# Interleaving two norm chains and shifting one product by a level in the delta-rule part of an eight-core decoder step

**Profiler page.** One profiled execution on the slowest core, in us unless ns is written; L12 is line 12 of the kernel. 1 busy time (PEld: TensorE's weight loads), 2 busy tenths in 40 slices (PEclk: granted clock), 3 DMA queues, 4 the chain that ended last, 5 costly groups with the idle time before them and its releaser, 6 DMA issues.

```text
span 12749.2 us, 226999 instructions; the slowest of 8 cores (12560.6 to 12749.2 us)
## 1 busy us (share of the span) xinstructions
PE 7828.6 (61%) x84624; PEld 6825.2 (54%) x84624; DVE 5035.4 (39%) x20224; ACT 4915.8 (39%) x20819; POOL 140.1 (1%) x200
## 2 busy tenths in 40 slices
PE   3667673774675576554756667367567567655555
PEld 2556563663564465544756656256456456544455
DVE  2333332552553354443323333145345445544322
ACT  2344442442443344553034444244334334445311
POOL 0000000000000000000000000000000000000000
PEclk6677775775676676766867777567667667666667
DMA  5230309006305301013421020530650360001222
GB/s 129 20 30 7 33 11 19 6 7 22 6 3 24 8 3 19 14 30 58 103 44 24 13 34 4 26 6 3 19 13 3 19 13 3 16 17 30 36 67 70
DMA packets 1078990, 320.72 MB, mean 25 GB/s; under 512 B 812510, under 2 KB 1039198, under 8 KB 1073502
## 3 DMA queue, kind: packets, MB, share of 16 engines
q1 hardware_dynamic: 942142, 215.82, 19.6%
q0 software_dynamic: 135744, 90.39, 6.0%
HBM read 287.97 MB, written 108.52 MB: 31 GB/s over the span
## 4 chain that ended last, share of the span: by engine, by line
PE 50%; ACT 18%; DMA 12%; DVE 12%; issue 4%; SPq 3%; another core or an unknown queue 1%; ACTq 0%; POOL 0%; DVEq 0%; POOLq 0%
PE pb L111 50%; DMA ue_s<-sconv 5%; SPq L223 3%; DMA op_y<-yTs 2%; ACT yf_ez@00_100_142 L111 1%; ACT yf_ez@10_133_175 L111 1%; DMA sa_x<-xp 1%; ACT pCb L111 1%; DMA on<-sA 1%; ACT dt.float_18@00_149_191 L111 1%; DVE pCs L111 1%; DMA oS<-sA 1%; ACT yf_rstd@10_132_174 L111 1%; ACT yf_rstd@00_99_141 L111 1%; DMA wo<-w_out 1%
## 5 line engine op out<-in xcount | busy, mean ns | idle before, releaser
L111 PE MATMUL pb<-xnT,wblk 128*128 128x128 bf16 (+1 forms) x40320 | 3000.5, 249 | 915.0 <-ACT )_dt.float_2@00_74_116 L111 244.8
L111 PEld LDWEIGHTS pb<-xnT,wblk 128*128 128x128 bf16 x40320 | 2903.7, 117 | 1007.4 <-ACT )_dt.float_2@00_74_116 L111 265.6
L111 PE MATMUL pb<-xnT,wg 128*1 128x128 bf16 (+1 forms) x13824 | 851.3, 219 | 111.2 <-issue 58.8
L111 PEld LDWEIGHTS pb<-xnT,wg 128*1 128x1 bf16 x13824 | 763.4, 85 | 162.8 <-issue 67.7
L111 PE MATMUL pb<-op_y,wo 128*128 128x128 bf16 (+1 forms) x9216 | 591.0, 234 | 318.4 <-DMA op_y<-yTs 219.6
L111 PEld LDWEIGHTS pb<-op_y,wo 128*128 128x128 bf16 x9216 | 585.3, 107 | 327.8 <-issue 315.6
L111 ACT COPY dt.float_18@00_149_191<-pb 128x128 f32<-128x128 f32 (+1 forms) x618 | 161.8, 262 | 944.1 <-PE pb L111 937.5
L111 DVE TENSOR_SCALAR _dt.bfloat_0@00_89_131<-pb,)_dt.float_0@00_88_130 128x128 bf16<-128x128 f32 x108 | 37.7, 349 | 1133.8 <-PE pb L111 973.5
L111 DVE TENSOR_TENSOR xT<-op_xo,pb 128x128 f32<-128x128 f32 (+1 forms) x576 | 162.3, 282 | 730.5 <-PE pb L111 724.1
L111 ACT ACTIVATE fx_sq<-xT 128x2048 bf16<-128x2048 f32 (+1 forms) x54 | 98.6, 1826 | 898.2 <-DVE xT L111 897.7
L111 ACT ACTIVATE )_dt.float_4@00_86_128<-pb 128x128 f32<-128x128 f32 x108 | 29.4, 272 | 1077.2 <-PE pb L111 1076.7
(11 more groups left out here) (519 smaller groups left out, 18896.9 us busy)
## 6 DMA issues: line engine op xcount, KB each, us to landing
wblk<-w_in POOLq DMA_DIRECT2D x140, 512.0 KB, 9.9
xres<-xT SPq DMA_DIRECT2D x34, 1024.0 KB, 5.7
op_xo<-xres SPq DMA_DIRECT2D x34, 1024.0 KB, 9.6
op_y<-yTs SPq DMA_DIRECT2D x34, 512.0 KB, 7.3
sa_x<-xp SPq DMA_DIRECT2D x16, 1024.0 KB, 8.3
wo<-w_out POOLq DMA_DIRECT2D x8, 2048.0 KB, 29.7
yp<-sa_x SPq DMA_DIRECT2D x16, 1024.0 KB, 5.0
oC<-sA SPq DMA_DIRECT2D x12, 1024.0 KB
```

The lines of the kernel that those rows point to most:

```text
L111: self.op(eng, lambda e: getattr(e, meth)(**args), reads, writes)
```

**Starting point.**

| what | value |
|---|---|
| time, median of 2 runs | 12711.07 us (12696.97 to 12725.16) |
| the profiled execution | 12750.84 us, its span 12749.2 us on core 0 |
| spans of the eight cores | 12560.6 to 12749.2 us |
| PE, PE weight load | 7828.6 us (61%), 6825.2 us (54%) |
| DVE, ACT | 5035.4 us (39%), 4915.8 us (39%) |
| mean granted PE clock, core 0 | 0.693 of full speed |
| chain that ended last | PE 50%, ACT 18%, DMA 12%, DVE 12% |

**Task.**

```python
qb = _l2norm(heads(conv[..., :W_B], H_B)) * (HEAD_DIM ** -0.5)
kb = _l2norm(heads(conv[..., W_B:2 * W_B], H_B))      # _l2norm: x * rsqrt(sum(x*x) + EPS)
...
A = jnp.where(strict, bc[..., None] * decay * jnp.einsum('nbhtd,nbhsd->nbhts', kc, kc), 0.0)
M = A + jnp.eye(c, dtype=A.dtype)
rhs = jnp.concatenate([bc[..., None] * vc, (bc * jnp.exp(G))[..., None] * kc], axis=-1)
sol = lax.linalg.triangular_solve(M, rhs, left_side=True, lower=True)
```

**Change tried.** The q and k norms are recorded as two chains that are issued in turn, each with its own buffers, in place of one after the other in shared ones. In the squaring loop, level n multiplies X by the power of level n-1, and the last product comes after the loop; A, B and X have two buffers each. In the convolution, the product with the gate is written over the gate's buffer. The number of instructions is unchanged.

```diff
-                c_ = T2(f"b_cs{i}")
-                TT(c_[:, :c], cv[:, :c], ex[:, :c], ALU.mult)
-                cs[i] = c_
+                TT(ex[:, :c], cv[:, :c], ex[:, :c], ALU.mult)
+                cs[i] = ex
...
-        for i in range(2):
-            sq = T2("b_sq", BF16); ACT(sq[:, :c], cs[i][:, :c], AF.Square)
-            ps = pbank(); MM(ps[:, :c], ones_b, sq[:, :c])
-            rn = T2("b_rn"); ACT(rn[:, :c], ps[:, :c], AF.Ln, bias=c_eps)
-            ACT(rn[:, :c], rn[:, :c], AF.Exp, scale=-0.5)
...
+        def l2_chain(i):
+            def f():
+                sq = T2(f"b_sq{i}", BF16); ACT(sq[:, :c], cs[i][:, :c], AF.Square)
+                ps = pbank(); MM(ps[:, :c], ones_b, sq[:, :c])
+                rn = T2(f"b_cv{i}"); ACT(rn[:, :c], ps[:, :c], AF.Ln, bias=c_eps)
+                ACT(rn[:, :c], rn[:, :c], AF.Exp, scale=-0.5)
...
+        par(l2_chain(0), l2_chain(1))
...
+        prevA = None
         for lev in range(nsq):
             pg = pbank()
             MM(pg[:c, 0:c], Bm[:c, :c], Am[:c, :c])
             if lev < nsq - 1:
                 MM(pg[:c, 128:128 + c], Am[:c, :c], Bm[:c, :c])
-            A2 = T2("b_A"); CP(A2[:c, :c], pg[:c, 0:c])
+            A2 = T2(f"b_A{lev % 2}"); CP(A2[:c, :c], pg[:c, 0:c])
             if lev < nsq - 1:
-                B2 = T2("b_B"); CP(B2[:c, :c], pg[:c, 128:128 + c], eng="dve")
-            ph = pbank(); MM(ph[:c, :c], A2[:c, :c], X[:c, :c])
-            Xn = T2("b_X"); TT(Xn[:c, :c], X[:c, :c], ph[:c, :c], ALU.add)
-            yield
-            X, Am = Xn, A2
+                B2 = T2(f"b_B{lev % 2}"); CP(B2[:c, :c], pg[:c, 128:128 + c], eng="dve")
+            if prevA is not None:
+                ph = pbank(); MM(ph[:c, :c], prevA[:c, :c], X[:c, :c])
+                Xn = T2(f"b_X{lev % 2}"); TT(Xn[:c, :c], X[:c, :c], ph[:c, :c], ALU.add)
+                X = Xn
+                yield
+            prevA, Am = A2, A2
             if lev < nsq - 1:
                 Bm = B2
+        ph = pbank(); MM(ph[:c, :c], prevA[:c, :c], X[:c, :c])
+        Xn = T2(f"b_X{nsq % 2}"); TT(Xn[:c, :c], X[:c, :c], ph[:c, :c], ALU.add)
+        X = Xn
```

More of the change, by code:

```diff
@@ L863, in gdn_tile @@
         yield
-        nf = []
-        for i in range(2):
-            sq = T2("b_sq", BF16); ACT(sq[:, :c], cs[i][:, :c], AF.Square)
-            ps = pbank(); MM(ps[:, :c], ones_b, sq[:, :c])
-            rn = T2("b_rn"); ACT(rn[:, :c], ps[:, :c], AF.Ln, bias=c_eps)
-            ACT(rn[:, :c], rn[:, :c], AF.Exp, scale=-0.5)
[L870 to L875, removed]
+        nf = [None, None]
+        def l2_chain(i):
[4 more added lines that the diff above has]
+                ACT(rn[:, :c], rn[:, :c], AF.Exp, scale=-0.5)
+                f_ = T2(f"b_nf{i}")
+                if i == 0:
+                    STT(f_[:, :c], cs[0][:, :c], RS, rn[:, :c], ALU.mult, ALU.mult)
+                else:
+                    TT(f_[:, :c], cs[1][:, :c], rn[:, :c], ALU.mult)
+                nf[i] = f_
+            return f
+        par(l2_chain(0), l2_chain(1))
         qf, kf = nf
@@ L906, in gdn_tile @@
         MM(pe_[:c, 128:128 + c], khT[:, :c], qhT[:, :c])
-        Bm = T2("b_B"); TT(Bm[:c, :c], pe_[:c, 0:c], dTS[:c, :c], ALU.mult)
+        Bm = T2("b_B1"); TT(Bm[:c, :c], pe_[:c, 0:c], dTS[:c, :c], ALU.mult)
         Aqk = T2("b_Aqk", BF16); TT(Aqk[:c, :c], pe_[:c, 128:128 + c], dTI[:c, :c], ALU.mult)
-        X = T2("b_X"); TT(X[:c, :c], ident[:c, :c], Bm[:c, :c], ALU.subtract)
+        X = T2("b_X0"); TT(X[:c, :c], ident[:c, :c], Bm[:c, :c], ALU.subtract)
         pf = pbank(); TR(pf[:c, :c], Bm[:c, :c])
-        Am = T2("b_A"); CP(Am[:c, :c], pf[:c, :c])
+        Am = T2("b_A1"); CP(Am[:c, :c], pf[:c, :c])
         yield
         nsq = int(math.log2(gs)) - 1
+        prevA = None
         for lev in range(nsq):
```

**After the run.** The edit saved 1.2% of the run time.

| what | before | after |
|---|---|---|
| time, median | 12743.66 us (12688.8 to 12898.36, 15 runs) | 12604.16 us (12518.63 to 12703.31, 16 runs) |
| ratio to before | 1 | 0.9875 (95% interval 0.9843 to 0.9908) |
| span of the profiled execution | 12749.2 us, core 0 | 12575.2 us, core 6 |
| mean granted PE clock of that core | 0.693 | 0.692 |

The kernel became faster by 1.25%, 0.92 to 1.57%; the ratio is taken from the runs in the faster of the chip's two states alone, so it is not the quotient of the two medians. The norms come first. This is the timeline of the changed kernel, of one pair of full tiles (the same tile in both lanes), from q's and k's sums to the first product of the k stage (start us, length us, engine, line, instruction, idle time and its releaser); `bfloat_1` is now k's square.

A forecast was written before the change was run, and what follows sets the result against it. No engine was taken as full; handoffs that PE waits for set the end. Norms and loop together gave 2.2 us a pair of tiles, times 102, 224 us: 12490 us, range 12380 to 12630 us.

The forecast's parts named there:

- The norms: q and k norms: interleaved squares remove PE's wait and let broadcasts escape slow clock; 1.5 us a pair of tiles.
- PE's wait for k's square: Norms: PE idles 1.15 us until k's square is there; interleaved, the gate broadcasts start about 1.0 us sooner.
- gate broadcasts that escape the slow clock: Norms: broadcasts may escape part of the slow clock; 0 to 1 us, 0.5 us likely.
- the slow clock comes from the idle time: Norms: the slow clock follows PE's idle time; a float32 product takes 0.48 us there and 0.77 us later.
- The loop: Squaring loop: shifting X's products by a level gains about 0.7 us net for each pair of tiles.
- a first level without products with X: Loop's first level, slow, 3.05 us: PE skips X's products there and gains about 0.6 us.
- three levels that gain little: Loop: X's product fills the wait for A's copy, but the next level still needs B; 0.18 us a level.
- an end that loses: Loop's end: the last two products with X follow each other through an addition on DVE; loses about 0.4 us.
- The clock: Loop: clock falls later, holds it slow; outweighs gains by 1.1 us a tile, 12820 us; slower by over 2%: chance 0.04.

**Why the prediction was right, and where its terms were off.**

The main cause of the measured outcome is the interleaving of the q and k norms, which took 2.02 us off each pair of tiles. With the new norms and the old squaring loop the kernel stood at 0.9855 of before (0.9792 to 0.9918), the whole change at 0.9875 (0.9843 to 0.9908): the shifted loop adds nothing that can be measured on top. By itself, behind the old norms, the shifted loop gave 0.9955 (0.9924 to 0.9986).

**The total.** Forecast were 12490 us and a gain of 1.7%, most likely within 2%, with a range up to 12630 us. Measured were 12604.16 us and 1.25%. The forecast rested on 2.2 us off each pair of tiles, 1.5 from the norms and 0.7 from the loop; 1.43 us were found: 2.02 won in the norms, 0.32 lost in the loop and 0.27 lost in the stages around them, which nothing was forecast for. That the time still came out in the range is in part luck: the norms were put 0.5 us too low and the loop 1.0 us too high, and the two errors partly cancel. The forecast also counted from 12711.07 us, the median of two runs, where fifteen runs gave 12743.66 us.

**The norms** were to give 1.0 us for PE's wait for k's square, which goes, plus about 0.5 us for gate broadcasts that escape the slow clock. They gave 2.02 us: 1.23 us from q's sum to the first broadcast (1.92 to 0.69 us) and 0.79 us from there to the k products (6.85 to 6.06 us), where the time at the half clock fell from 4.43 to 2.30 us. Both gains came, and both were sized too low. That the slow clock comes from the idle time, as the forecast's words can be read, is not shown: in the two pairs read closely the clock fell 4.25 and 4.84 us after q's sum, with PE busy just before in both; the broadcasts came sooner, and the fall did not.

**The loop**, with each product with X shifted to the next level, was to give 0.7 us net; this is the step that failed. Its length rose from 10.40 to 10.72 us. The terms were seen: a first level without products with X (0.6 us), three levels that gain little (0.18 us each) because they still wait for B's copy, an end that loses (0.4 us) because the last two products with X follow each other through an addition. Read at the full clock, with extra products ahead of the loop, they are 0.19, three times 0.12, and minus 0.47 us, which leaves 0.08 us. At the half clock the first level did gain what was forecast, in the pair read closely 3.05 to 2.39 us. But the products that it leaves out run in the second level, still at the half clock: the second and third level took 2.69 and 2.27 us, against 2.05 and 1.80 before. The forecast took the first level's gain as if it were the loop's, and priced the levels after it at the full clock. With the old norms put back and the shifted loop kept, the loop's mean fell by 0.15 us.

**The clock** had been named as the way to a slower kernel: it falls later and then holds the loop at the slow rate, at a price of 1.1 us a pair net. It came, in part, and was not put into the likely sum. With the new norms and the old loop, the loop grew from 10.40 to 10.71 us, with 5.62 us at the half clock in place of 4.92 us. In the full change 6.71 us were at the half clock. In the two pairs read closely the slow stretch is equally long, 10.24 and 10.25 us, but the loop is reached sooner in it: it began 6.66 us ahead of the loop before (3520.65 and 3527.31) and 3.65 us ahead of it after (3476.36 and 3480.01). So part of what the norms won was given back where nothing had been planned for it.

**What to carry to other kernels.**

A wait that goes counts only as far as the next wait on the same recurrence: filling PE's wait for A bought little while the next level still waited for B behind it, and the two products that follow each other at the end cost nearly as much (0.47 us) as the four levels ahead of them had won (0.55 us). Where short products run at a clock that falls and rises within each tile, price a stage by the clock that it will meet in its new place, not the one it meets now. Time two edits alone before crediting both.

**What the runs showed of the hardware.**

In the pairs shown the granted clock was at one of two levels, 0.50 and 1.00; a third, 0.81, stands in the traces of before and after for 1.5 and 1.6 ms, of about 100 ms on the eight cores together. These are the stretches around a fall and a rise, before and after (stretch and length in us, busy us and instructions of PE, its weight load, DVE, ACT and POOL, then the granted clock, the DMA share and GB/s):

```profile
3518.30:3520.65 2.35, 2.35 (x22) 2.35 (x22) 0.49 (x2) 0.93 (x4) 0.00 (x0) 1.00 0.03 7
3520.65:3530.89 10.24, 7.74 (x34) 6.54 (x34) 5.74 (x28) 2.38 (x8) 0.00 (x0) 0.50 0.00 0
3530.89:3541.13 10.24, 7.33 (x58) 5.98 (x58) 6.18 (x24) 2.83 (x12) 0.00 (x0) 1.00 0.00 1
```

```profile
3472.21:3476.36 4.15, 3.87 (x32) 3.67 (x32) 1.85 (x10) 2.30 (x10) 0.00 (x0) 1.00 0.01 4
3476.36:3486.61 10.25, 7.71 (x34) 6.80 (x35) 5.16 (x25) 1.94 (x8) 0.00 (x0) 0.50 0.00 0
3486.61:3493.43 6.82, 4.76 (x35) 3.98 (x34) 4.96 (x21) 1.51 (x6) 0.00 (x0) 1.00 0.00 1
```

In the changed kernel PE was busy for 3.87 of the 4.15 us before the clock fell, with the gate broadcasts, products whose operands have one partition; in the kernel before, the clock fell in the midst of the same products, with PE busy for 2.35 of 2.35 us. Extra products with 128 partitions, bfloat16, brought it back ahead of the loop: with them the loop met 0.10 us of the half clock in place of 4.92 us. The Trainium skill, "TensorE: Matmul & The Clock Gate", section "What's actually happening", has the two levels, 1.2 and 2.4 GHz, and says that "the default state is throttled, and activity releases the throttle". The rows above agree on two levels, one half of the other; but activity as such did not keep the clock here, since it fell while PE was busy. No run here parted the operands' height from other causes.

With the full change, the slow stretch began 4.84, 4.84, 4.97, 5.02, 5.04 and 5.04 us after q's sum in six pairs in a row, while before it wandered between 2.28 and 5.67 us. Over all eight cores the middle half of these falls lay between 4.88 and 5.04 us after q's sum with the change, and between 4.18 and 4.99 us before. Why the tile and the clock fell into step, and whether that is why the loop of the full change met 6.71 us of the half clock where the old loop behind the same norms met 5.62 us, was not tried and stays open.
